# Hybrid decoder layer on 8 cores: eight tiles normed in one run, the first weight block loaded by columns, four projection steps in banks of their own

### What does this kernel compute?

```python
def layer(x, pos, ssm0, conv0, kbuf, vbuf, mk, mv, lp):
    mix, ... = mixer(rmsnorm(x, lp['norm_mix']), pos, ssm0, conv0, kbuf, vbuf, lp)
    x = x + mix
    x = x + cross_attn(rmsnorm(x, lp['norm_x']), mk, mv, lp)
    x = x + ffn(rmsnorm(x, lp['norm_ffn']), lp)

def mixer(h, ...):
    proj = h @ lp['w_in']
    z, xbc, dt_raw, q, k, v = jnp.split(proj, [...], axis=-1)
    xbc, conv_new = causal_conv(xbc, conv0, lp['conv_w'], lp['conv_b'])   # 4 taps, silu
    xs, bm, cm = jnp.split(xbc, [...], axis=-1)
    ...                                       # SSD scan, window attention, output projection
```

### What was edited?

- All eight tiles of the earlier part are normed in one run ahead of the steps. Their squares go to `sqx`, a part of `xs_p` not yet in use, in place of `xn`, so that a tile's Square no longer waits for the transposes of the tile two before; its Copy does.
- The x/B/C weight is stored by blocks of 128 columns. Block 0 comes in four transfers by columns with a semaphore each: the first at once, the others when x tiles 1, 3 and 4 have landed. Step n (0 to 3) waits for its own columns. Blocks 1 and 2 come in four transfers by columns on one semaphore.
- Steps 0 to 3 write into PSUM banks 4 to 7, one each, while the norms' transposes use the other four banks; their transposes back move behind steps 5 to 8 (`XT`). ScalarE evicts step 0 only after the Copy of tile 7.
- `NA` begins at step 5 (tile 8) in place of step 3. Block 1 is requested after the Copy of tile 6 in place of tile 3; `gn` comes behind x tile 10 on SyncE's queue in place of the start on ScalarE's.

```diff
-    NA = {3: 8, 5: 9, 7: 10, 10: 11, 12: 12, 14: 13, 16: 14, 19: 15, 22: 16}
+    NA = {5: 8, 7: 9, 9: 10, 11: 11, 13: 12, 15: 13, 17: 14, 19: 15, 22: 16}
+    XT = {4: (), 5: (0,), 6: (1, 2), 7: (3, 4), 8: (5, 6)}
...
         for t in range(4):
-            pe_norm('in', t, FR)
-        for n in range(NX):
+            pe_norm('in', t, LO)
+        for n in range(4):
+            pe.wait_ge(*at(XSEM[n], 'x0', n))
+            if n == 0:
+                pe.wait_ge(*at('dve.nT', 'in', 3, 1))
+            pe_xb(n, (4 + n,))
+            if n >= 1:
+                pe_norm('in', 3 + n, LO)
+        pe_norm('in', 7, LO)
+        for n in range(4, NX):
...
             pe_xb(n)
-            if n >= 2:
-                pe_xtr(n - 2)
-            if 1 <= n < 4:
-                pe_norm('in', 3 + n, FR)
+            for k in XT.get(n, (n - 2,)):
+                pe_xtr(k)
...
-            if t >= 2:
+            if t >= 8:
                 act.wait_ge(*at('pe.ntr', tag, t - 2, 1))
-        act.activation(out=xn_of(tag, t)[0:rows], in_=src[0:rows], func=AF.Square,
+        act.activation(out=sqx if tag == 'in' and t < 8 else xn_of(tag, t)[0:rows], in_=src[0:rows], func=AF.Square,
...
         act.wait_ge(*at('dve.rstd', tag, t))
+        if tag == 'in' and 2 <= t < 8:
+            act.wait_ge(*at('pe.ntr', tag, t - 2, 1))
...
-        for t in range(5):
-            if t < 4:
+        for t in range(9):
+            if t < 8:
                 act_norm_a('in', t)
             if t >= 1:
                 act_norm_b('in', t - 1)
...
             act_xb(n)
-            if n < 4:
-                act_norm_a('in', 4 + n)
-                act_norm_b('in', 4 + n)
...
-        for t in range(4):
+        for t in range(8):
             dve_rstd('in', t)
             if t >= 1:
                 dve_nT('in', t - 1)
-        dve_nT('in', 3)
+        dve_nT('in', 7)
...
-        load_w('x0')
-        pool.wait_ge(*at('act.xn', 'in', 3))
+        for c4 in range(4):
+            if c4 >= 1:
+                t = (1, 3, 4)[c4 - 1]
+                pool.wait_ge(*at('x%d' % t, t))
+            pool.dma_start(out=wxb[0][:, c4], in_=w_xbc[0, :, c4]).then_inc(*sig(XSEM[c4], 'x0', c4, by=16))
+        pool.wait_ge(*at('act.xn', 'in', 6))
         load_w('x1')
```

More of the change, by code:

```diff
@@ L160, in build @@
     w_dk = din("w_dk", [128, NK, 272])
-    w_xbc = din("w_xbc", [3, 128, NK, 512])
+    w_xbc = din("w_xbc", [3, 128, 4, NK, 128])
     w_z = din("w_z", [2, 128, NK, 512])
@@ L240, in build @@
     W_AT = A.top
-    wxb = A.ring("wxb", 3, [128, NK, 512], BF16)
+    wxb = A.ring("wxb", 3, [128, 4, NK, 128], BF16)
     DK_AT = A.top
@@ L264, in build @@
     xin += Place(nc, T_AT, SBUF_HI).ring("xine", 4, [128, D], F32)
+    sqx = xs_p[:, 4:6, :].rearrange("p t c -> p (t c)")
     def xslot(t):
@@ L389, in build @@
             'wo0': 'we', 'wo1': 'wf', 'wo2': 'wg', 'wo3': 'we', 'xk': 'wg', 'xv': 'we', 'xq': 'wf'}
+    XSEM = ('wg0', 'wg1', 'wu0', 'wu1')
     def wslot(name):
@@ L509, in pe_ktr, with pe_xb @@
         pe.transpose(bankb(b)[:, 0:rows], kbb_of(i)[0:rows], identb[0:rows, 0:rows]).then_inc(*sig('pe.kvp', 'ktr', i))
-    def pe_xb(n):
+    def pe_xb(n, ring=FR):
         g, cc = ORDER[n]
-        wcol = ks(wxb[cc // 4][:, :, (cc % 4) * 128:(cc % 4 + 1) * 128])
+        wcol = ks(wxb[cc // 4][:, cc % 4])
         src = hTp[:, :, g * 512:(g + 1) * 512] if g < 2 else hT[:, :, (g - 2) * 512:(g - 1) * 512]
-        b = pe_bank(FR, ('xb', n), ('act.tap', n))
+        b = pe_bank(ring, ('xb', n), ('act.tap', n))
         pe_acc(bank(b), wcol, ks(src)).then_inc(*sig('pe.xb', n))
     def pe_ch(cc):
-        wcol = ks(wxb[2][:, :, (cc % 4) * 128:(cc % 4 + 1) * 128])
+        wcol = ks(wxb[2][:, cc % 4])
         b = pe_bank(FR, ('ch', cc), ('act.ch', cc))
@@ L563, in pe_front @@
         for t in range(4):
-            pe_norm('in', t, FR)
-        for n in range(NX):
+            pe_norm('in', t, LO)
[8 more added lines that the diff above has]
+        for n in range(4, NX):
             g, cc = ORDER[n]
             m = n - NP
-            if n == 4:
-                pe_norm('in', 7, FR)
             if m == 0:
@@ L575, in pe_front @@
                 pe_kv(9)
-            if n in (0, 8, 16):
+            if n in (8, 16):
                 pe.wait_ge(*at(*wsem('x%d' % (n // 8))))
@@ L1122, in act_front @@
         for i in range(4):
-            act.dma_start(out=hvs[:, i, :], in_=hv[i].partition_broadcast(128)).then_inc(*sig('cst2', by=16))
-        act.dma_start(out=gn, in_=gnorm.partition_broadcast(128)).then_inc(*sig('cst2', 'all', by=16))
+            act.dma_start(out=hvs[:, i, :], in_=hv[i].partition_broadcast(128)).then_inc(*sig('cst2', *(('all',) if i == 3 else ()), by=16))
         act.wait_ge(*at('dve.one', 'const'))
-        for t in range(5):
-            if t < 4:
+        for t in range(9):
+            if t < 8:
                 act_norm_a('in', t)
@@ L1610, in dve_front @@
                 dve_steps_b('s', 1, TS, 8, dt_o[0:TS, 8:9, :])
[L1611 to L1614, removed]
             if n - 3 in NA:
@@ L1617, in dve_front @@
             dve_conv(n)
-            if n < 4:
-                dve_rstd('in', 4 + n)
             if n in NA:
@@ L1709, in dve_ymix @@
     def dve_ymix(c, rows):
+        if c == 0:
+            dve.wait_ge(*at('cst', 'gn'))
         dve.wait_ge(*at('act.gstd', c))
@@ L1965, in load_w @@
         n = src.shape[2]
+        if name in ('x1', 'x2'):
+            for c4 in range(4):
+                pool.dma_start(out=dst[:, c4], in_=src[:, c4]).then_inc(*sig(*sem, by=16))
+            return
         for k0 in range(0, NK, 4):
@@ L2179, in sp_program @@
             load_x(t)
+            if t == 10:
+                sp.dma_start(out=gn, in_=gnorm.partition_broadcast(128)).then_inc(*sig('cst', 'gn', by=16))
         sp.wait_ge(*at('act.xn', 'in', 16))
@@ L2304, in block_weights @@
         f0 += nf
-    return dict(w_dk=kb(dk, 272)[0], w_xbc=kb(w[:, COL_XBC:COL_XBC + 1536], 512), w_z=kb(w[:, COL_Z:COL_Z + 1024], 512),
+    return dict(w_dk=kb(dk, 272)[0], w_xbc=np.ascontiguousarray(kb(w[:, COL_XBC:COL_XBC + 1536], 128).reshape(3, 4, 128, NK, 128).transpose(0, 2, 1, 3, 4)), w_z=kb(w[:, COL_Z:COL_Z + 1024], 512),
                 w_q=kb(w[:, cols], 512), w_out=kb(g('w_out'), 512), w_xq=kb(g('w_xq'), 512)[0], w_xk=kb(g('w_xk'), 512)[0],
```

### Where does the old version spend its time?

The page is one execution under the profiler, slowest core; times in us unless marked ns, Lnnn a source line. Parts: engine busy times, 40 slices in busy tenths (PEclk is TensorE's granted clock), DMA queues, the critical chain, the costliest instruction groups (busy, mean ns, idle before and its releaser), DMA issues.

```text
span 2077.5 us, 33930 instructions; the slowest of 8 cores (2054.3 to 2077.5 us)
## 1 busy us (share of the span) xinstructions
PE 1785.8 (86%) x12764; PEld 998.4 (48%) x12764; DVE 827.3 (40%) x1485; ACT 612.1 (29%) x918; POOL 319.1 (15%) x538
## 2 busy tenths in 40 slices
PE   2588898888884399896599999999999989999997
PEld 1245453434330144452344486446844764484464
DVE  2467765877757511507521132112301321141127
ACT  3788553555553200823920000000000000000004
POOL 0100113433330000012111011110201022021100
PEclk9799999999895599997899999999999999999998
DMA  8351355000058266649244437451643263145434
GB/s 235 78 135 52 47 82 91 1 1 1 1 85 271 91 140 129 121 86 161 46 62 63 65 52 107 68 80 27 96 78 61 36 108 67 37 68 99 79 82 172
DMA packets 72557, 174.46 MB, mean 84 GB/s; under 512 B 10544, under 2 KB 19504, under 8 KB 68784
## 3 DMA queue, kind: packets, MB, share of 16 engines
q0 software_dynamic: 55616, 111.24, 34.1%
q1 hardware_dynamic: 15776, 60.40, 9.0%
q10 hardware_dynamic: 1008, 0.67, 0.1%
HBM read 264.10 MB, written 21.42 MB: 137 GB/s over the span
## 4 chain that ended last, share of the span: by engine, by line
PE 66%; DVE 9%; ACT 8%; DMA 8%; issue 7%; POOL 1%; DVEq 0%; ACTq 0%; SPq 0%; POOLq 0%
PE ps L474 55%; DMA wu<-w_up 3%; PE ps L619 3%; ACT xn L1034 2%; PE ps L631 2%; DMA xine<-xpv 1%; PE ps L646 1%; DMA h0f<-sssm 1%; DVE cacc L1501 1%; ACT L1037 1%; DVE rden L1847 1%; DMA wblk<-cmk 1%; DMA s_ssm<-h0f 1%; PE ps L692 1%; DVE dcy L1431 1%
## 5 line engine op out<-in xcount | busy, mean ns | idle before, releaser
L474 PE MATMUL ps<-mixT,wg 128*128 128x512 bf16 (+1 forms) x2112 | 354.7, 322 | 21.5 <-DMA wu<-w_up 20.0
L474 PE MATMUL ps<-mixT,wu 128*128 128x512 bf16 (+1 forms) x2112 | 346.0, 317 | 0.0
L1394 ACT ACTIVATE sg<-ps 128x512 f32<-128x512 f32 x132 | 62.3, 472 | 884.8 <-PE ps L474 881.1
L1431 DVE TENSOR_TENSOR aT<-sg,ps 128x512 bf16<-128x512 f32 x132 | 70.1, 532 | 595.2 <-PE ps L474 594.7
L474 PE MATMUL ps<-wd,aT 128*128 128x256 bf16 x2432 | 271.0, 273 | 4.8 <-DVE aT L1431 3.7
L474 PEld LDWEIGHTS ps<-mixT,wg 128*128 128x128 bf16 x2112 | 163.3, 99 | 195.0 <-issue 34.2
L474 PEld LDWEIGHTS ps<-wd,aT 128*128 128x128 bf16 x2432 | 235.6, 98 | 32.3 <-issue 5.5
L474 PEld LDWEIGHTS ps<-mixT,wu 128*128 128x128 bf16 x2112 | 161.3, 98 | 166.1
L1431 DVE TENSOR_TENSOR resid<-resid,ps 128x256 f32<-128x256 f32 (+1 forms) x344 | 156.4, 463 | 172.4 <-PE ps L474 169.9
L474 PE MATMUL ps<-wblk,mixT 128*128 128x512 bf16 (+1 forms) x576 | 128.2, 383 | 1.1 <-ACT mixT L1243 1.1
L1501 DVE SCALAR_TENSOR_TENSOR cacc<-cbuf,cw,cacc 128x512 f32<-128x512 f32 x132 | 99.1, 751 | 73.1 <-ACT cacc L1065 63.3
(11 more groups left out here) (302 smaller groups left out, 2079.8 us busy)
## 6 DMA issues: line engine op xcount, KB each, us to landing
wg<-w_gate POOLq DMA_DIRECT2D x88, 256.0 KB, 8.3
wu<-w_up POOLq DMA_DIRECT2D x88, 256.0 KB, 12.4
wd<-w_down POOLq DMA_DIRECT2D x50, 320.0 KB, 6.0
xin<-xo SPq DMA_DIRECT2D x8, 1024.0 KB, 5.7
wblk<-w_out POOLq DMA_DIRECT2D x16, 512.0 KB, 15.2
h0f<-sssm SPq DMA_DIRECT2D x16, 512.0 KB, 5.5
s_ssm<-h0f SPq DMA_DIRECT2D x16, 512.0 KB, 4.2
xin<-xo SPq DMA_DIRECT2D x32, 256.0 KB, 9.4
```

The source lines that it names most:

```text
L474: i = pe.matmul(out, lhsT=lhs[k], rhs=rhs[k], start=(k == 0), stop=(k == n - 1))
L1394: act.activation(out=sg[k % 2][:, 0:gsz], in_=bank(B.of[('fg', n, c2, gi)])[:, 0:gsz], func=AF.Silu).then_inc(*sig('act.sg', n, c2, gi))
L1431: dve.tensor_tensor(out=out, in0=in0, in1=in1, op=op).then_inc(*sig(*(mark or ('dve.step',))))
```

### How long did it take before?

| | us |
|---|---|
| time, median of 3 (lowest, highest) | 2077.51 (2076.12, 2077.81) |
| profiled execution, time / span of the slowest core | 2078.76 / 2077.5 |
| spans of the 8 cores | 2054.3 to 2077.5 |
| busy PE / DVE / ACT / POOL | 1785.8 / 827.3 / 612.1 / 319.1 |

### Faster or slower?

Faster: a run takes 0.8% less time than it did.

The changed kernel took 2066.3 us in the profiled execution; against the kernel before the ratio is 0.992, with a 95% interval of 0.9899 to 0.9942. On 2077.5 us that is 16.6 us less (12.0 to 21.0). Two of its five executions were disturbed (2249.0 and 2272.6 us) and stay out of the ratio; the other three took 2066.3, 2060.2 and 2059.9 us, so the 2060.9 us that the ratio gives is the number to compare.

The account below looks back on a forecast made before the run. The prediction took a chain through ScalarE, VectorE and the loads, not TensorE, to bound the kernel's front. 29 us won at the fifth step's convolution, less 5.5 to 7 for one norm more, net about 24, gave 2053.5 us (2044 to 2065).

Parts of the forecast that it names:

- The main cause: x/B/C projection: fifth step, at 91.1 us behind the transposed eighth tile, starts near 56 to 58; convolution near 70, 29 us won.
- the time at which the eighth tile is ready: Front: loads at about 300 GB/s land the eighth tile at 45 us; ScalarE, 4.4 us a tile, ends near 52.
- One norm more in the later steps: Later projection steps: the norm of tile 8 falls there and costs 5.5 to 7 us with its table loads.
- the rest carries it to the end: Behind the front: everything is released by progress, so the net gain of about 24 us reaches the kernel's end.
- The strongest way to be slower: Front: tile seven held until 60 us, four steps 7 us each, ninth step 10 us more: 2082 us; slower 0.05.

### Why was the prediction right in its direction and 7 us too large in its size?

The prediction was 2053.5 us, between 2044 and 2065, 24 us faster. Measured were 2060.9 us, 16.6 us faster.

**The main cause is as predicted: the fifth step of the projection no longer waits for a tile that is normed between evictions.** Its first eviction comes at 72.8 us in place of 97.6. In the kernel before ScalarE went from 57 to 86 us through the norms of tiles 5 to 7, half of tile 8's, the evictions of steps 2 and 3, three Silus and six table loads in turn; a load stands ahead of each Silu that follows a norm and ahead of each Sqrt that follows a Silu. Two of its rows:

```profile
80.23 1.28 ACT L1073 ACT_TABLE_LOAD   x1
...
81.52 0.63 ACT L1073 ACTIVATE xcb<-cacc 128x512 bf16<-128x512 f32 x1
```

Six loads of 1.28 us are 7.7 us; with the norms in one run there is a single load between the first tile's and the eviction of step 4. The Trainium skill, "ScalarE: Activation LUTs", section "What ACT_TABLE_LOAD costs", counts about 1283 ns for the load and about 1380 ns of draining, 2.66 us for each switch. The load agrees; the draining is not in these rows, where the Silu starts 0.01 us after the load, and the Copy before the load ended 0.02 us ahead of it.

ScalarE was not alone in this wait. TensorE had transposed tile 7 by 82.3 us, but VectorE wrote tiles 6 and 7 only from 86.25 us on: the reciprocal of tile 8, which the kernel before normed at step 3, stands ahead of them in its queue and waited for ScalarE.

```profile
80.46 1.86 PE L489 MATMUL ps<-identb,xn 128*128 128x128 bf16 x16 [5.78 <-ACT xn L1043]
...
85.81 0.16 DVE L1437 RECIPROCAL nst<-nst 128x1 f32<-128x1 f32 x1 [7.70 <-ACT nst L1037]
...
86.25 4.61 DVE L1431 TENSOR_TENSOR hTp<-ps,nrms 128x1024 bf16<-128x1024 bf16 x4
```

Without that reciprocal tile 7 could have been written some 6 us earlier, an estimate: 82.3 us and one copy of 2.3 us, for 90.9. The change also moves tile 8 to step 5. What that move, the table loads and the banks would each give alone was not tried.

**What the prediction did not see is how much hangs on the other two parts.** It took the loads for a matter of when tile 7 lands, and the freed squares for nothing. With the run of norms and the banks alone, the block loaded at the start and the squares waiting as before, step 4 led by 12.8 us; with the freed squares as well by 17.3; with the block behind the tiles as well by 16.8; with all three by 24.8. The loads put into the kernel before, without the run, gave 4.8. The reason is a chain that the rows of the kernel before could have shown: once tile 3 is transposed, TensorE works through the first two steps, and only behind them the transposes of tile 4, on which VectorE's next reciprocal and so ScalarE's next Copy wait. In the changed kernel tile 7 follows tile 3 by 23.3 us, with the block at the start by 23.5, so the time of tile 3 decides, and the weight block and the waiting Squares both delay it (40.2 us in the changed kernel, 46.7 with the block at the start, 44.4 with the squares waiting, 48.2 with both; the waiting Squares also stretch the way from tile 3 to tile 7, to 26.1 and 25.8 us). That moving those first two steps behind the norms would shorten the 23.3 us was not tried.

**The term that was mis-sized: the time at which the eighth tile is ready.** The prediction let it hang on the loads, which were to land it at 45 us, and on ScalarE's 4.4 us a tile, so that step 4 would start at 56 to 58 us and its convolution come near 70, 29 us won. Step 4 started at 63.7 us and its convolution came at 76.6, 22.3 us won; these 6.7 us are nearly all of the 7.4 us by which the time was missed. (The 12.9 us between the two were as forecast.) The tile did land late, at 50.6 us: 11.1 MB moved in the first 50 us, 221 GB/s and not 300, with the weight block counted as written, 512 KB a transfer. But that is not what held step 4: with the block at the start the tile landed 2.6 us earlier than in the changed kernel and was transposed 6.7 us later. What the sum had at nothing is TensorE, which from tile 3 on works without a break through the four postponed steps (L483) and the transposes between them (L498). From the chain that ended last, on core 0 of the changed kernel:

```profile
40.77 8.57 PE ps L483 x31
49.34 0.89 PE ps L498 x16
50.24 0.43 PE ps L483 x2
50.67 0.05 issue
50.72 2.97 PE ps L483 x13
53.69 0.89 PE ps L498 x16
54.58 3.45 PE ps L483 x16
58.04 0.89 PE ps L498 x16
```

That is 18.2 us from 40.77 to 58.93; then come tile 7's own transposes and VectorE's copies of tiles 6 and 7, which end at 63.2 us on this core.

**One norm more in the later steps, 5.5 to 7 us, was right in size and came in one place.** Core 0's lead at the convolutions is 22.3 us at step 4 and 16.8 us at the last step, 5.5 us less. Told by the first evictions, the lead first grew, from 24.8 us at step 4 to 26.6 at step 19, and then 8.8 us of it went at step 20. Tile 14 is normed one step later than before, so VectorE copies its transposes out after the dt and k/v block and not ahead of it, and TensorE has to wait 3.5 us for the bank that they hold. With tile 14 back at step 16 that wait was gone, but 5.3 us were lost at steps 17 to 19, and 20.0 us reached the last step. With tile 14 at step 18 the lead was 27.5 us at step 20; 2.9 us of it went at steps 21 and 22 and 6.1 us at step 24, which needs tile 15; 18.7 us reached the last step. So the loss came in each of the three places tried, 6.5 us with tile 14 at step 16, 9.4 at step 17 and 8.8 at step 18 (the lead before the loss, 26.5, 26.6 and 27.5 us, less that at the last step; 1.3 us also went, from 6.2 to 4.9, in the kernel before with the loads alone, which has no norm more). That the norm more is its cause fits all three and is not shown apart from the other places in `NA`. The bank order is the smaller part, 2.8 us of the lead at the last step.

**That the rest carries it to the end was right.** The lead is 17.2 us at the last step of the projection, 17.3 us where the FFN starts, and 16.6 us in the time. It varies from core to core: 14.1 to 19.4 us at the last step, 12.4 to 21.2 where the FFN starts.

**The strongest way to be slower did not come.** It had tile 7 held by the loads until 60 us and the ninth step held for 10 us by the next weight block. The ninth step was evicted at 97.0 us, 25.4 us earlier than before.

**The ratios of the experiments hold a second difference.** On their two chips the ratios are better than the leads by 5 to 12 us wherever the lead is 5 us or more (the kernel with tile 14 at step 16 led by 20.0 us at the last step and was 1.47%, 30.7 us, faster). The cores' clocks on record tell why. In every execution of the kernel before that stands behind these ratios, at least one pair of cores has a core with a mean granted clock of 0.91 to 0.923; in all other pairs both cores have 0.927 or more. The two cores of such a pair took 2077.1 and 2075.3 us on the two chips, in the mean; those of the other pairs took 2063.4 and 2063.5 us. Counted by the other pairs alone, times follow leads within 2 us:

| kernel | lead at the last step, us | other pairs ahead of the kernel before, us |
|---|---|---|
| block at the start | 9.9 | 11.3 |
| loads alone, in the kernel before | 4.9 | 5.6 |
| tile 14 at step 16 | 20.0 | 19.9 |
| squares waiting | 9.0 | 7.0 |
| block at the start and squares waiting | 5.2 | 6.7 |
| tile 14 at step 18 | 18.7 | 18.5 |

The time of the change itself is free of this: no pair has such a clock in the profiled execution of the kernel before, nor in the three executions of the changed kernel.

### What carries over to other kernels?

A run of like activations saves its table loads, but look at what stands between the members of the run on the other engines: here the order of the first loads and a buffer shared by a square and its result decided 12.0 of the 24.8 us, mostly because both delay the tile behind which TensorE begins its steps. Work that is taken off an early chain can come due later, here at step 20; follow the lead step by step to the first place where it drops, and ask which in-order queue stands ahead of the buffer that is waited for there. When transposes and accumulators take banks from one ring, an accumulator can wait for a copy that its data don't need.

### What did the runs show of the hardware that was not expected?

In the FFN one core of each pair (0 and 1, 2 and 3, 4 and 5, 6 and 7) is slower, by 11 to 19 us in the kernel before and the changed one, and which one it is can change from kernel to kernel. The gate matmuls of cores 0 and 1, in the changed kernel (busy, mean ns, then the idle time before them and what ended it):

```profile
L483 PE MATMUL ps<-mixT,wg 128*128 128x512 bf16 (+1 forms) x2074 | 345.6, 318 | 13.6 <-DMA wu<-w_up 9.9 <-DVE mixT L1442 1.4 <-issue 0.3
...
L483 PE MATMUL ps<-mixT,wg 128*128 128x512 bf16 (+1 forms) x2112 | 356.1, 323 | 21.4 <-DMA wu<-w_up 19.9 <-DVE mixT L1442 1.4
```

Core 1 waits 19.9 us for the up-projection's weight, core 0 9.9 us; from its first to its last gate matmul core 0 takes 935.5 us and core 1 954.6 us, so these waits are about half of the difference; the rest is not explained. In the kernel before it was the other way round, 953.3 and 936.2 us. So the slowest core's span alone would have shown 12.5 us for the change, core 0's 31.9 us, and core 1's 5.9 us the other way.

In the profiles of two of the kernels that gained little (the loads of the change put into the kernel before, and the changed kernel with the block at the start and the squares waiting) the cores of some pairs had a lower clock from 320 to 500 us, 0.79 where the others had 0.91 to 0.92. Cores 1 and 2 of the kernel with the loads alone, from 320 to 600 us (busy time of PE, PEld, DVE, ACT and POOL with instructions in brackets, granted clock, DMA share, GB/s):

```profile
320.00:600.00 280.00, 248.52 (x1346) 111.40 (x1345) 194.06 (x349) 141.57 (x239) 101.86 (x79) 0.83 0.11 19
...
320.00:600.00 280.00, 236.07 (x1392) 111.39 (x1414) 204.77 (x368) 147.80 (x252) 103.69 (x87) 0.92 0.11 22
```

The granted clock was a mean of 0.83 of the upper level (2.4 GHz) on core 1 and 0.92 on core 2, both in the same work, and from its first to its last q matmul core 1 took 269.6 us and core 2 255.3 us. Four of the eight cores of this kernel and two of the other took 269 to 270 us; every other core of all eight traces took 254.6 to 257.6 us. These six cores are those whose clock over the whole span is 0.919 to 0.922 there. By that sign a pair was low in all 22 executions of the kernel before that stand behind the experiments' ratios, in 6 of 7 with the loads alone, in 6 of 10 with the block at the start and the squares waiting, in 1 of 4 with the squares waiting alone and with tile 14 at step 18, and in none of 4 with the block at the start alone and with tile 14 at step 16: on the whole the smaller the lead, the more often. What sets it off is not shown.
